# First mixer norm: weights put on the turned rows, its root applied at the eviction of q, k and v, the first weight unit split in halves, and the small loads issued later

### Which function is being tuned?

```python
def rms_norm(x, g, eps=RMS_EPS):
    y = x * lax.rsqrt(jnp.mean(x * x, axis=-1, keepdims=True) + eps)
    return y * g

# layer 0
xn = rms_norm(h, norm_mix[0])              # (256, 1024)
qkv = xn @ w_qkv                           # (1024, 3072)
q, k, v = jnp.split(qkv, [1024, 2048], axis=-1)
q = apply_rope(rms_norm(q, q_norm), cos, sin)     # norms over heads of 64
k = apply_rope(rms_norm(k, k_norm), cos, sin)
# causal differential attention, w_o, then SwiGLU, then the layer's gated embedding
# layer 1: pooling mixer, top-2-of-8 expert SwiGLU, gated embedding
```

### What does the change do?

The rows of `x` are turned as they land, without root and gain. The gain is loaded as eight rows of 128, turned to one value per partition (`gain_col`), and multiplied into the turned rows by VectorE as it reads them from PSUM. The split into `a_hi` and `a_lo` is then taken from SBUF, in the order first halves of both token tiles, then second halves. The squares and the root are formed after units 0 to 2 are split, and the root is the scale of the eviction of each block, which is now one instruction per token tile. Unit 0 is loaded and split in two halves, with products that follow the halves. The filler matmuls are 40 instead of 30. The small loads are issued behind the fourth unit instead of the second, `p` behind the sixth instead of the fourth.

```diff
+            sp.dma_start(gain_row, dram["norm_mix"][0].rearrange("(c p) -> c p", p=P)).then_inc(gain_row_landed, 16)
             for tt in range(TT):
                 sp.dma_start(resid[:, tt, :], dram["x"][0, tt * P:(tt + 1) * P, :]).then_inc(x_landed[tt], 16)
-            sp.dma_start(gain_bc[0], dram["norm_mix"][0].partition_broadcast(P)).then_inc(gain_landed0, 16)
...
-                    load(sp, u, chunks(dram["attn_w_qkv"][0], 4 * half, 4, block_at(b), 512))
-                    if u == 1:
+                    if u == 0:
+                        for c, landed_at in ((0, half_landed), (2, landed[0])):
+                            sp.dma_start(raw[:, 0, 512 * c:512 * c + 1024].rearrange("p (c n) -> p c n", c=2),
+                                         chunks(dram["attn_w_qkv"][0], c, 2, block_at(b), 512)).then_inc(landed_at, 16)
+                    else:
+                        load(sp, u, chunks(dram["attn_w_qkv"][0], 4 * half, 4, block_at(b), 512))
+                    if u == 3:
                         load_small()
-                    if u == 3:
+                    if u == 5:
                         for layer in range(2):
...
             pe.wait_ge(consts_ready, 1)
-            transpose_norm(0)
-            keep_clock(0, 30)
-            for u in range(6):
+            pe.wait_ge(gain_row_landed, 16)
+            nc.tensor.transpose(ps[:, 2, 0:KD], gain_row, ident[0:KD, 0:KD]).then_inc(gain_turned, 1)
+            for q in range(4):
+                tt, b = q // 2, q % 2
+                if b == 0:
+                    pe.wait_ge(x_landed[tt], 16)
+                for c in range(4):
+                    last = nc.tensor.transpose(ps[:, 4 + q, c * P:(c + 1) * P],
+                                               resid[:, tt, (4 * b + c) * P:(4 * b + c + 1) * P], ident[:, :])
+                last.then_inc(xs_transposed, 1)
+            keep_clock(0, 40)
+            for c0 in (0, 2):
+                if c0 == 0:
+                    pe.wait_ge(half_lo, 1)
+                else:
+                    unit(0)
+                for tt in range(TT):
+                    pe.wait_ge(xt_lo_ready, tt + 1)
+                    for c in (c0, c0 + 1):
+                        last = product(ps[:, tt, :], acts(c, tt), weights(0, c, 0, 512, 512), c == 0, False)
+            last.then_inc(unit_used, 1)
+            unit(1)
+            for tt in range(TT):
+                pe.wait_ge(xt_lo_ready, 3 + tt)
+                last = tile512(1, 1, tt, tt)
+            last.then_inc(unit_used, 1)
+            for u in range(2, 6):
...
-            square_norm(0)
-            transposed_hi(0, (0, 1))
-            split_hi(0)
-            transposed_hi(0, (2, 3))
+            FIRST = ((0, 0), (1, 0), (0, 1), (1, 1))
+
+            def first_hi(m):
+
+                tt, b = FIRST[m]
+                act.wait_ge(xs_ready, m + 1)
+                nc.scalar.activation(quarter(a_hi, tt, b), xs[:, tt, 512 * b:512 * b + 512].rearrange("p (c s) -> p c s", c=4),
+                                     ACT.Copy).then_inc(xt_hi_ready, 1)
+
+            first_hi(0)
+            first_hi(1)
+            for at, ready, done in ((0, half_landed, half_hi), (1024, landed[0], hi_ready)):
+                act.wait_ge(ready, 16)
+                nc.scalar.activation(w_hi[:, 0, at:at + 1024], raw[:, 0, at:at + 1024], ACT.Copy).then_inc(done, 1)
             split_hi(1)
+            first_hi(2)
+            first_hi(3)
+            split_hi(2)
+            for q in range(4):
+                tt, b = q // 2, q % 2
+                act.wait_ge(x_landed[tt], 16)
+                nc.scalar.activation((qk_scratch, tmp)[tt][:, 512 * b:512 * b + 512], resid[:, tt, 512 * b:512 * b + 512], ACT.Square, scale=D ** -0.5,
+                                     accum_out=mean_sq[:, q:q + 1]).then_inc(squares_ready, 1)
...
-                nc.scalar.activation(block_of(b), pair_of(b), ACT.Copy).then_inc(block_copied, 1)
+                if b == 0:
+                    act.wait_ge(rstd_ready, 2)
+                for tt in range(TT):
+                    nc.scalar.activation(block_of(b)[:, tt, :], pair_of(b)[:, tt, :], ACT.Copy,
+                                         scale=rstd[:, 8 + tt:9 + tt]).then_inc(block_copied, 1)
...
-            norm_rows(0)
-            transposed_lo(0, (0, 1))
-            split_lo(0)
-            transposed_lo(0, (2, 3))
+            def first_gain(m):
+
+                tt, b = FIRST[m]
+                dve.wait_ge(xs_transposed, 2 * tt + b + 1)
+                g = gain_col[:, 4 * b:4 * b + 4].unsqueeze(2).to_broadcast([P, 4, P])
+                nc.vector.tensor_tensor(xs[:, tt, 512 * b:512 * b + 512].rearrange("p (c s) -> p c s", c=4),
+                                        bank4(4 + 2 * tt + b), g, ALU.mult).then_inc(xs_ready, 1)
...
+            first_gain(0)
+            first_gain(1)
+            first_lo(0)
+            first_lo(1)
+            for at, ready, done in ((0, half_hi, half_lo), (1024, hi_ready, lo_ready)):
+                dve.wait_ge(ready, 1)
+                nc.vector.tensor_tensor(w_lo[:, 0, at:at + 1024], raw[:, 0, at:at + 1024],
+                                        w_hi[:, 0, at:at + 1024].bitcast(F32), ALU.subtract).then_inc(done, 1)
+            first_gain(2)
+            first_gain(3)
             split_lo(1)
+            first_lo(2)
+            first_lo(3)
+            split_lo(2)
+            norm_mean(0, 0)
+            norm_mean(0, 1)
```

More of the change, by code:

```diff
@@ L115, in trunk @@
         smax = sb("smax", [P, 3, 4])
+        gain_col = sb("gain_col", [P, KD])
         esum = sb("esum", [P, 2 * HEADS, 4])
@@ L151, in trunk @@
         p_sb = qkv[:, :, 2 * D:2 * D + 512].rearrange("p l (t n) -> p l t n", t=TT)
+        gain_row = tmp[0:KD, 3 * 512:3 * 512 + P]
         lam_in = tmp[:, D + P:D + P + 4 * DH].rearrange("p (a d) -> p a d", a=4)
@@ L168, in trunk @@
         (hi_ready, lo_ready, unit_used,
-         x_landed0, x_landed1, p_landed, gain_landed0, gain_landed1, small_landed, scale_landed, bias_landed, consts_ready,
+         x_landed0, x_landed1, gain_row_landed, gain_turned, gain_col_ready, half_landed, half_hi, half_lo, p_landed, gain_landed0, gain_landed1, small_landed, scale_landed, bias_landed, consts_ready,
          dve_chain, pool_chain, tile0_used, counts_inverted, bands_ready, mixer_scaled,
@@ L185, in trunk @@
          hi_ready lo_ready unit_used
-         x_landed0 x_landed1 p_landed gain_landed0 gain_landed1 small_landed scale_landed bias_landed consts_ready
+         x_landed0 x_landed1 gain_row_landed gain_turned gain_col_ready half_landed half_hi half_lo p_landed gain_landed0 gain_landed1 small_landed scale_landed bias_landed consts_ready
          dve_chain pool_chain tile0_used counts_inverted bands_ready mixer_scaled
@@ L594, in attend @@
                 if j % 8 == 0:
-                    pe.wait_ge(block_copied, 3 * (j // 8 + 1))
+                    pe.wait_ge(block_copied, 6 * (j // 8 + 1))
                 if j % 4 == 0 and j:
@@ L605, in _ @@
             pe.wait_ge(consts_ready, 1)
-            transpose_norm(0)
-            keep_clock(0, 30)
-            for u in range(6):
+            pe.wait_ge(gain_row_landed, 16)
[25 more added lines that the diff above has]
+            for u in range(2, 6):
                 b = u // 2
                 if u == 4:
-                    pe.wait_ge(block_copied, 1)
-                block512(u, u % 2, (2 * (b % 2), 2 * (b % 2) + 1), norm=0 if b == 0 else None)
+                    pe.wait_ge(block_copied, 2)
+                block512(u, u % 2, (2 * (b % 2), 2 * (b % 2) + 1))
                 if u == 3:
@@ L630, in _ @@
                 if k % 4 == 0:
-                    pe.wait_ge(block_copied, b - 1)
+                    pe.wait_ge(block_copied, 2 * b - 2)
                 if tt == 0:
@@ L647, in _ @@
                 if k == 9:
-                    pe.wait_ge(block_copied, 5)
+                    pe.wait_ge(block_copied, 10)
                     pe.wait_ge(qk_rotated, 3)
@@ L663, in wo_granule @@
                 if g == 8:
-                    pe.wait_ge(block_copied, 6)
+                    pe.wait_ge(block_copied, 12)
                 last = product(ps[:, 2 * tt + n, :], acts(c, tt), weights(U_WO + n, c, 0, 512, 512), c == 0, False)
@@ L942, in square_norm @@
                     tt, b = QUARTERS[n][q]
-                    if n == 0:
-                        act.wait_ge(x_landed[tt], 16)
-                    elif n < 5:
+                    if n < 5:
                         act.wait_ge(resid_ready, 4 * (n - 1) + q + 1)
@@ L971, in sigmoids @@
                     nc.scalar.activation(sig[tt], ps[:, GATE_BANKS[layer][q], :], ACT.Sigmoid).then_inc(sig_ready, 1)
-            square_norm(0)
-            transposed_hi(0, (0, 1))
-            split_hi(0)
-            transposed_hi(0, (2, 3))
-            split_hi(1)
+            FIRST = ((0, 0), (1, 0), (0, 1), (1, 1))
[9 more added lines that the diff above has]
```

(38 more changed lines are left out.)

### Where does the old version spend its time?

How to read it: one execution, slowest core, us unless ns; L and a number is a source line. 1 busy time by engine, 2 the same in 40 slices (tenths; PEclk the granted TensorE clock), 3 DMA queues, 4 the chain that set the end, 5 groups by cost and what they waited for, 6 DMA issues and landing times.

```text
span 1440.9 us, 19508 instructions
## 1 busy us (share of the span) xinstructions
PE 1399.3 (97%) x7214; PEld 1177.6 (82%) x7214; DVE 1146.5 (80%) x888; ACT 930.5 (65%) x786; POOL 74.3 (5%) x97
## 2 busy tenths in 40 slices
PE   7998999999889999999999999999999999999998
PEld 6875999997878888888888888888888888888876
DVE  5896555446768989889988988988898898888875
ACT  5666443434657777767776776777767677767763
POOL 2120800001200000000000000000000000000000
PEclk9999999999999999999999999999999999999999
DMA  8632665555369789999999999999999999999970
GB/s 309 244 126 85 217 211 176 185 195 172 136 211 371 293 327 345 372 377 338 353 375 336 347 373 335 359 362 365 347 350 366 343 352 363 378 323 358 363 269 30
DMA packets 193789, 422.99 MB, mean 294 GB/s; under 512 B 8912, under 2 KB 32976, under 8 KB 193744
## 3 DMA queue, kind: packets, MB, share of 16 engines
q1 hardware_dynamic: 193744, 422.37, 81.1%
HBM read 421.30 MB, written 1.05 MB: 293 GB/s over the span
## 4 chain that ended last, share of the span: by engine, by line
PE 87%; DVE 5%; ACT 3%; issue 2%; SPq 1%; DMA 1%; POOL 0%; POOLq 0%; ACTq 0%; DVEq 0%
PE ps L264 27%; PE ps L266 27%; PE ps L265 27%; DVE w_lo L244 3%; PE ps L842 2%; PE ps L718 2%; ACT w_hi L239 2%; PE ps L858 1%; DMA raw<-in_attn_w_qkv_dram 1%; DVE xs L1254 1%; ACT y_hi L1184 0%; POOL rstd L1755 0%; PE ps L574 0%; PE ps L601 0%; SPq L295 0%
## 5 line engine op out<-in xcount | busy, mean ns | idle before, releaser
L244 DVE TENSOR_TENSOR w_lo<-raw,w_hi 128x2048 fp32r<-128x2048 f32 x393 | 895.3, 2293 | 192.5 <-ACT w_hi L239 191.8
L239 ACT ACTIVATE w_hi<-raw 128x2048 fp32r<-128x2048 f32 x393 | 751.9, 1916 | 183.9 <-PE ps L266 175.1
L264 PE MATMUL ps<-w_hi,xe_hi 128*128 128x512 f32 x896 | 355.6, 397 | 3.0 <-DVE w_lo L244 1.7
L266 PE MATMUL ps<-w_hi,xe_lo 128*128 128x512 f32 x896 | 349.7, 390 | 0.0
L265 PE MATMUL ps<-w_lo,xe_hi 128*128 128x512 f32 x896 | 349.5, 390 | 0.0
L264 PE MATMUL ps<-w_hi,h_t_hi 128*128 128x512 f32 x536 | 210.4, 393 | 3.4 <-DVE h_t_lo L1510 1.8
L266 PE MATMUL ps<-w_hi,h_t_lo 128*128 128x512 f32 x536 | 208.9, 390 | 0.0
L265 PE MATMUL ps<-w_lo,h_t_hi 128*128 128x512 f32 x536 | 208.7, 389 | 0.0
L264 PEld LDWEIGHTS ps<-w_hi,xe_hi 128*128 128x128 f32 x896 | 168.6, 188 | 39.5 <-DVE w_lo L244 5.0
L266 PEld LDWEIGHTS ps<-w_hi,xe_lo 128*128 128x128 f32 x896 | 168.4, 188 | 36.1
L265 PEld LDWEIGHTS ps<-w_lo,xe_hi 128*128 128x128 f32 x896 | 168.7, 188 | 33.3
(11 more groups left out here) (213 smaller groups left out, 1217.8 us busy)
## 6 DMA issues: line engine op xcount, KB each, us to landing
raw<-in_moe_w_gate_dram SPq DMA_DIRECT2D x112, 1024.0 KB, 6.1
raw<-in_moe_w_down_dram SPq DMA_DIRECT2D x111, 1024.0 KB, 6.2
raw<-in_moe_w_up_dram SPq DMA_DIRECT2D x110, 1024.0 KB, 6.4
raw<-in_attn_w_qkv_dram SPq DMA_DIRECT2D x12, 1024.0 KB, 13.3
raw<-in_ffn_w_gate_dram SPq DMA_DIRECT2D x11, 1024.0 KB, 5.2
raw<-in_ffn_w_up_dram SPq DMA_DIRECT2D x11, 1024.0 KB, 5.2
raw<-in_ffn_w_down_dram SPq DMA_DIRECT2D x11, 1024.0 KB, 4.7
raw<-in_ple_w_gate_dram SPq DMA_DIRECT2D x8, 1024.0 KB, 7.9
```

The source lines that it names most:

```text
L239: nc.scalar.activation(w_hi[:, u % SPLIT, :], raw_slot(u), ACT.Copy).then_inc(hi_ready, 1)
L244: nc.vector.tensor_tensor(w_lo[:, u % SPLIT, :], raw_slot(u), w_hi[:, u % SPLIT, :].bitcast(F32), ALU.subtract).then_inc(lo_ready, 1)
L264: nc.tensor.matmul(out, x[0], w[0], start=first, stop=False)
L266: return nc.tensor.matmul(out, x[1], w[0], start=False, stop=last)
```

### How fast was the old version?

| what | value |
|---|---|
| median of three executions | 1443.7 us |
| the profiled execution's own time | 1442.6 us |
| its span in the trace | 1440.9 us |
| TensorE (PE) busy | 1399.3 us, 97% |
| VectorE (DVE) busy | 1146.5 us, 80% |
| ScalarE (ACT) busy | 930.5 us, 65% |
| GpSimd (POOL) busy | 74.3 us, 5% |
| chain that ended last: PE / DVE / ACT / DMA | 87% / 5% / 3% / 1% |
| HBM read | 421.30 MB |

### What was expected?

TensorE was taken as the limit from the third weight unit on; starting that unit at 21.7 instead of 27.45 us gains 5.7 us, against perhaps 0.3 us in attention, for a forecast of 1438.2 us, range 1435.3 to 1441.8.

### What happened to the run time?

New time over old: 0.9972, so close to no change.

The changed kernel takes 1439.47 us (median of 20 executions, 1437.33 to 1442.17), the kernel before 1443.26 us beside it: ratio 0.9972, 95% interval 0.9966 to 0.9979, a gain of 3.8 us or 0.28%. The profiled execution has a span of 1437.7 us after 1440.9, and its own time is 1439.45 us. Busy time is nearly unchanged: TensorE 1400.4 us, VectorE 1147.2 us, ScalarE 932.2 us.

The account below looks back on a forecast made before the run.

Parts of the forecast that it names:

- TensorE waits for its inputs in the first 27 us, and later is the limit, so that a shift there is kept: Whole kernel: TensorE runs without a gap from 27.45 us, and the TensorE-bound rest should keep the 5.7 us shift.
- Turning starts near 4.3 us and ends near 6.8: Kernel start: turning x begins near 4.3 us instead of 8.63; forty fillers then take 3.7 us.
- The first half unit has landed near 7 us, so products start near 10.5: First weight unit: half landed, rounded and subtracted by 10 us; products from about 10.5 instead of 15.38.
- Two units take 11.2 us from there, to 21.7: First two weight units: TensorE takes 11.2 us as before, reaching the third unit at 21.7 instead of 27.45.
- The wait of 0.90 us ahead of the third unit vanishes: Third weight unit: issued early and long split by 21.7 us, so TensorE's wait goes, 0.9 of 5.7 us.
- 4.9 us for the earlier start: Kernel start: the part of the 5.7 us gain credited to TensorE's products starting earlier.
- The root is off the path, and the evictions in two cost about 0.3 us: Root has until the first eviction; six evictions cut in two cost perhaps 0.3 us on the path in attention.
- The rival, late small loads that stop VectorE and TensorE: Ahead of fifth unit and rotation: late loads idle TensorE 6 to 8 us, giving 1444.5 us; no separate chance given.

### Why was the prediction right in its direction and too large in its size?

**The main cause.** The gain of 3.8 us (1443.26 to 1439.47 us, ratio 0.9972) comes from two parts that bring little or nothing alone. The start of the third weight unit's products is the later of two times: when TensorE has done the first two units, and when the third unit has landed and is split. Before, these were 26.55 and 27.45 us. With the small loads moved alone, the second time no longer counts and the third unit starts 0.78 us earlier (the kernel took 1442.32 us against 1442.82). With the turning of raw rows and the halved first unit alone, and the loads in their old place, TensorE is done by about 23.5 us and then waits 3.35 us for a unit that was issued at 12.70 us (1442.95 us: no gain). With both, it starts at 23.66 us, 3.79 earlier.

The starts of ScalarE's first k copy say the same: 45.91 us before, 44.99 with the loads alone, 46.78 with the earlier start alone, 41.99 with both. With the earlier start alone and 50 more filler matmuls that kept the clock up the copy starts at 44.87, but VectorE, which the late third and fourth unit hold back as well, then takes this lead away: at 196 us that kernel is 0.06 us behind the one before. Of the 3.9 us, 0.9 hang on the halves of the first unit: with it whole the copy starts at 42.91. How the rest, about 3 us, divides between the turning of raw rows, the gain as a column and the later squares was not tried. In the kernel before VectorE waited 1.90 us for the broadcast gain, so that issuing the gain first might alone have brought part of it:

```profile
7.73 0.75 DVE L1254 SCALAR_TENSOR_TENSOR xs<-resid,rstd,wide 128x512 f32<-128x512 f32 x1 [1.90 <-DMA wide<-in_norm_mix_dram]
```

**TensorE waits for its inputs in the first 27 us, and later is the limit, so that a shift there is kept.** Right. Nearly all of the lead at 42 us (3.92 us) is still there at 192 us (3.69 us), and TensorE's waits behind 30 us are nearly the same in both kernels, apart from small ones as that of 0.21 us for VectorE at 50 us. But TensorE is the limit by a small margin only: with the small loads early VectorE became the limit up to 54 us.

**Turning starts near 4.3 us and ends near 6.8.** It started at 4.50, and the fillers behind it started at 7.78. That is about 1 us late, and without effect: the 40 fillers took 2.40 us (60 ns each) and not the forecast 3.7 (92 ns each, as before), and TensorE then stood idle for 1.29 us.

**The first half unit has landed near 7 us, so products start near 10.5.** This step failed, by 0.96 us. The half had landed at 9.09 us; rounding it took 1.06 us, subtracting it about 1.2 us, and the first product started at 11.46. The landing time was an estimate without a row behind it, and 2.1 us too early. That the start was only 0.96 us late is in part luck: rounding and subtracting had been given 3 us and took 2.4, and the fillers had been thought to hold TensorE until 10.5. The transfers do not run at an even rate there: the changed kernel moved 391 GB/s from 3 to 5 us, 224 from 5 to 7 and 383 from 7 to 9. The dip is of another depth in each execution, 229 GB/s in the kernel before, 284 in the second run of the changed kernel and 355 with the first unit whole.

**Two units take 11.2 us from there, to 21.7.** This step failed too, by 0.94 us. The sum took the second unit for ready. It had landed at 13.12 us, was rounded by 15.07 and subtracted by 17.38, and the subtraction for the second half of the rows stood behind it on VectorE until 18.00; TensorE had finished the first unit by 17.2. The two misses, 0.96 and 0.94 us, are nearly the whole difference between the forecast third-unit start of 21.7 us and the measured 23.66, and they take the forecast gain of 5.5 us to about 3.6 us, near the 3.69 of the trace at 192 us.

**The wait of 0.90 us ahead of the third unit vanishes.** Right; the kernel before with nothing changed but its loads lost it too. But to count it as an addend of 0.9 us beside 4.9 us for the earlier start hid that the loads are the condition of the rest: with the loads in their old place the earlier start brought nothing (1442.95 us against 1442.82).

**The root is off the path, and the evictions in two cost about 0.3 us.** Right. The root was formed from 21.07 to 22.14 us; the first eviction started at 23.86, when TensorE was done, and did not wait for the root. Attention gave back 0.23 us of the lead, where 0.3 was forecast; one eviction in two took ScalarE 0.24 us longer.

**The rival, late small loads that stop VectorE and TensorE.** It did not happen. VectorE had 9.56 us of work between 30 and 40 us, and TensorE was busy for all 10.

### What carries over to other kernels?

At the start of a kernel, write down for each of the first few tiles two times, when the engine would be free for it and when its input is ready, and take the later; an earlier start of the first tile is worth only what the third tile's load lets through. Many small loads belong behind the large ones that the first products need, and giving them to another engine was no way round it here, where they shared the DMA engines. Size the first landings by landings that the trace shows in its first microseconds, not by a guess, and follow each tile through every instruction that stands ahead of it on its engine. Measure what is kept of a shift behind the last point where another engine can become the limit.

### What was not expected of the hardware?

A wait can cost twice. With the early small loads, TensorE was without a matmul for 3.35 us and returned at a granted clock of 0.50 for some 3 us; with the small loads on GpSimd it was idle for 3.68 us and the clock read 0.50 between 20 and 25 us. Idle times of 0.90, 0.94 and, with the first unit whole, 2.52 us left it at 1.00. The Trainium skill, in "TensorE: Matmul & The Clock Gate", section "Part 1: The HAM clock gate", names two states of this clock, 1.2 and 2.4 GHz. The traces agree: the windows here that lie within one stretch read 0.50 or 1.00, and I take the values between for windows that hold both.

The same falls are a source of scatter far from the change. The windows of 420 to 430 us, in the expert stage's start, first of the kernel before with its loads moved, then of the variant with early loads and fillers:

```profile
420.00:430.00 10.00, 10.00 (x47) 8.32 (x47) 6.72 (x4) 7.83 (x6) 0.00 (x0) 1.00 0.79 284
```

```profile
420.00:430.00 10.00, 9.13 (x30) 7.46 (x31) 4.65 (x5) 4.46 (x4) 0.00 (x0) 0.66 0.74 259
```

From the table load ahead of the experts to the last norm's root the first took 1010.52 us (396.76 to 1407.28), the second 1014.78 us (397.70 to 1412.48), and the kernel before, with a clock of 0.83 in that window, 1011.87 us (397.64 to 1409.51). The expert stage's instructions are the same in all three. Of the 4.3 us between the first two, 2.8 arise between 412 and 440 us, and most of the rest behind 1395 us, where the second has a clock of 0.92 between 1400 and 1420 us. A difference as large as the whole gain can so arise far from the change; a change of this size is read from its own stage and from many executions, not from one span.

Cutting one 1 MB load in two moved its end from 9.31 us to 10.43, though its first half came only at 9.09. In two other traces with the halves the end came at 10.15 and 10.28. Part of this is the dip at 5 to 7 us, which was smallest in the one trace of the whole unit (355 GB/s, against 224 to 330); what the cut itself costs is not shown.
